# Retention state update of a two-layer decoder step: keys read in place, one head pair at a time, and the next layer's small loads issued earlier

**Profiler page.** One profiled execution on the slowest core, in us unless ns is written; L12 is line 12 of the kernel. 1 busy time (PEld: TensorE's weight loads), 2 busy tenths in 40 slices (PEclk: granted clock), 3 DMA queues, 4 the chain that ended last, 5 costly groups with the idle time before them and its releaser, 6 DMA issues.

```text
span 837.5 us, 13390 instructions
## 1 busy us (share of the span) xinstructions
PE 811.5 (97%) x5250; PEld 459.4 (55%) x5250; DVE 477.8 (57%) x1101; ACT 176.0 (21%) x361; POOL 132.6 (16%) x201
## 2 busy tenths in 40 slices
PE   7999999999999999999999999999999999999995
PEld 4664554586555545455466545547755545555452
DVE  3497788264115554467655977764611455446676
ACT  3214122311221111211221221142022111121113
POOL 0031020011121202431000400200211311115120
PEclk9999999999999999999999999999999999999999
DMA  9942973879999999999990329348799999999971
GB/s 321 321 148 122 374 186 99 290 251 393 415 416 414 414 416 413 413 400 414 348 349 6 151 107 295 106 104 332 303 406 414 417 412 418 413 414 392 414 318 61
DMA packets 91962, 259.64 MB, mean 310 GB/s; under 512 B 30764, under 2 KB 42432, under 8 KB 76218
## 3 DMA queue, kind: packets, MB, share of 16 engines
q1 hardware_dynamic: 82426, 247.01, 77.1%
q0 software_dynamic: 7680, 8.91, 3.2%
q10 hardware_dynamic: 1792, 2.84, 0.9%
HBM read 265.22 MB, written 15.18 MB: 335 GB/s over the span
## 4 chain that ended last, share of the span: by engine, by line
PE 89%; DVE 5%; issue 2%; SPq 2%; ACT 1%; DMA 1%; DVEq 0%; ACTq 0%
PE psum L1149 28%; PE psum L1172 13%; PE psum L809 13%; PE psum L749 8%; PE psum L818 7%; PE psum L1006 4%; PE psum L1201 4%; PE psum L1195 2%; PE psum L828 2%; PE psum L755 1%; PE psum L1045 1%; DMA ring<-in_w_in 1%; PE psum L1186 1%; PE psum L884 1%; PE psum L1035 1%
## 5 line engine op out<-in xcount | busy, mean ns | idle before, releaser
L1149 PE MATMUL psum<-ring,arena 128*64 128x256 f32 x1888 | 220.5, 382 | 2.7 <-issue 1.2
L1149 PEld LDWEIGHTS psum<-ring,arena 128*64 128x64 f32 x1888 | 135.5, 137 | 70.5 <-issue 12.1
L1172 PE MATMUL psum<-ring,arena 128*64 128x512 f32 x480 | 116.2, 596 | 1.7 <-issue 1.7
L809 PE MATMUL psum<-ring,uT 128*128 128x512 f32 x256 | 113.6, 596 | 0.9 <-DVE uT L1383 0.9
L1950 DVE TENSOR_TENSOR x<-x,psum 128x512 f32<-128x512 f32 x80 | 51.4, 683 | 50.3 <-PE psum L1201 45.2
L1895 DVE TENSOR_TENSOR arena<-psum,gff 128x512 f32<-128x512 f32 x64 | 43.6, 686 | 61.0 <-PE psum L749 61.0
L809 PEld LDWEIGHTS psum<-ring,uT 128*128 128x128 f32 x256 | 47.6, 190 | 55.2 <-issue 54.2
L2353 POOL DMA_INDIRECT rows<-xn_scratch,sg x32 | 33.7, 1054 | 233.7 <-PE psum L749 118.1
L2214 ACT ACTIVATE arena<-psum,sg 128x512 f32<-128x512 f32 x64 | 44.0, 687 | 114.9 <-PE psum L1172 113.0
L1903 DVE SCALAR_TENSOR_TENSOR arena<-arena,psum 128x128 f32<-128x128 f32 x64 | 18.4, 287 | 85.7 <-ACT arena L2233 72.1
L1172 PEld LDWEIGHTS psum<-ring,arena 128*64 128x64 f32 x480 | 35.4, 137 | 54.6 <-issue 52.8
(11 more groups left out here) (350 smaller groups left out, 908.9 us busy)
## 6 DMA issues: line engine op xcount, KB each, us to landing
ring<-in_moe_w SPq DMA_DIRECT2D x178, 1024.0 KB, 18.0
ring<-in_w_in SPq DMA_DIRECT2D x24, 1024.0 KB, 13.8
ring<-in_w_out SPq DMA_DIRECT2D x8, 1024.0 KB, 7.3
y_scratch<-in_w_out SPq DMA_DIRECT2D x1, 2304.0 KB, 17.8
arena<-in_state_ret SPq DMA_DIRECT2D x16, 128.0 KB, 5.9
out<-arena SPq DMA_DIRECT2D x16, 128.0 KB, 2.5
xn_scratch<-rows ACTq DMA_DIRECT2D x4, 512.0 KB, 4.5
mixT<-in_moe_w SPq DMA_DIRECT2D x2, 1024.0 KB, 4.9
```

The source lines that it names most:

```text
L809: i = pe.matmul(b, uTk[:, k, 128 * t:128 * t + 128], w[:, k, :], start=k == 0, stop=k == KT - 1)
L1149: i = pe.matmul(b[64 * j:64 * j + 64, 0:FE], xsT[:, u // 2, k, s], weight13(e, j, k), start=k == 0, stop=k == KT - 1, skip_group_check=True)
L1172: i = pe.matmul(b[64 * q:64 * q + 64, :], hT[:, q, f, :], weight2(4 * it + 2 * pair + q, f, j), start=f == 0, stop=f == 1, skip_group_chec ...
```

**Starting point.**

| what | value |
|---|---|
| three runs | 839.37, 836.45, 839.73 us; median 839.37 us |
| the profiled execution | 839.37 us, span 837.5 us |
| busy in the span: TensorE | 811.5 us (97%) |
| busy: VectorE, ScalarE, GpSimd | 477.8, 176.0, 132.6 us |
| TensorE's granted clock, mean of the span | 0.996 |
| TensorE busy from 400 to 440 us (layer boundary) | 39.23 of 40 us |
| TensorE busy from 124 to 140 us (around `su`, layer 0) | 15.11 of 16 us |
| VectorE busy from 124 to 140 us | 14.12 of 16 us |

**Reference program.**

```python
def step(S, qkv):
    qc, kc, vc = qkv
    inner = jnp.einsum('bhid,bhjd->bhij', qc, kc) * dmat
    o = jnp.einsum('bhij,bhjd->bhid', inner, vc) + jnp.einsum('bhid,bhde->bhie', qc, S) * xi[None, :, :, None]
    S_new = g_chunk[None, :, None, None] * S + jnp.einsum('bhjd,bhje->bhde', kc * zeta[None, :, :, None], vc)
    return S_new, o
...
for l in range(DEPTH):
    ...
    xs, h, ca, cb, S = layer(xs, state_lru_h[l], state_lru_conv[l], state_conv[l], state_ret[l], pos_s, l)
```

**Patch.** The values of a head pair are spread directly from where they lie (partitions 0 to 31), into a buffer of two places used in turn, and the keys are read in place by TensorE; the copies to other partitions go. The four pairs become four steps of TensorE's program, at different points: `su0` after `os`, `su1` after `ht`, `su2` and `su3` where all four were. GpSimd spreads pair 2 once pair 0 is done, and pair 3 once pair 1 is. The bank order is changed to match. Apart from that, the loads of layer 1's conv states and router weights move into the expert loop of layer 0, behind the weights of pair 13 of 16.

```diff
-    put("vmask", np.tile(s[:, None] // DT == np.arange(NB)[None, :], (4, 1)))
+    put("vmask", s[:, None] // DT == np.arange(NB)[None, :], 32)
@@ bank_plan
-             ("S1", 6), ("g1", 3), ("lnm", 7), ("to0", 0), ("xse", 1), ("xso", 5), ("os", 4), ("lnv", 7),
-             ("w00", 3), ("ht", 0), ("to1", 1), ("w01", 5), ("su0", 2), ("su1", 4), ("su2", 0), ("su3", 6), ("to2", 7)]
+             ("S1", 6), ("g1", 3), ("lnm", 7), ("to0", 0), ("xse", 1), ("xso", 5), ("os", 4), ("su0", 2), ("lnv", 7),
+             ("w00", 3), ("ht", 0), ("su1", 4), ("to1", 1), ("w01", 5), ("su2", 0), ("su3", 6), ("to2", 7)]
@@ buffers
-        Vx = rows[:, 0, :].rearrange("p (q b e) -> p q b e", q=2, b=NB)
-        k4, v4 = rows[:, 1, 0:2 * HD], rows[:, 1, 2 * HD:4 * HD]
+        Vx = rows[0:32, :, :].rearrange("p i (q b e) -> p i q b e", q=2, b=NB)
@@ sync, expert loop and after it
                     expert(l, it, b)
+                    if p == 13 and l + 1 < DEPTH:
+                        xfull(sp, "h", EARLY % 4, EARLY // 4, l)
+                        load_states(sp, l + 1)
+                        load_router(sp, l + 1)
...
                             project_in(l + 1, g)
-                        if kind == "h":
-                            load_states(sp, l + 1)
-                    load_router(sp, l + 1)
@@ tensor
-                def new_states():
-
-                    pe.wait_ge(vx_ready, l + 1)
-                    for m in range(4):
-                        b = start(l, f"su{m}")
-                        g = slice(32 * m, 32 * m + 32)
-                        for q in range(2):
-                            i = pe.matmul(b[64 * q:64 * q + 64, :], k4[g, HD * q:HD * q + HD], Vx[g, q, :, :], start=True, stop=True,
-                                          skip_group_check=True)
-                        done(i, f"su{m}")
+                def new_states(m):
+
+                    pe.wait_ge(vx_ready, 4 * l + m + 1)
+                    b = start(l, f"su{m}")
+                    for q in range(2):
+                        h = 64 * (2 * m + q)
+                        i = pe.matmul(b[64 * q:64 * q + 64, :], kr[0:32, 2, h:h + 64], Vx[:, m % 2, q, :, :], start=True, stop=True,
+                                      skip_group_check=True)
+                    done(i, f"su{m}")
...
                 done(i, "os")
+                pe.wait_ge(kz_ready, 3 * l + PLACE[2])
+                new_states(0)
                 pe.wait_ge(ln_sq, l + 1)
...
                 done(i, "ht")
+                new_states(1)
                 turn_out(1)
...
                 mixed(0, 1, (0, 1, 4, 5, 6, 7))
-                new_states()
+                new_states(2)
+                new_states(3)
                 turn_out(2)
@@ gpsimd
-                pool.wait_ge(kz_ready, 3 * l + 3)
+                vm = bc(C("vmask", 32).unsqueeze(2), [32, NB, HD])
                 for m in range(4):
-                    for src, dst in ((v, v4), (kr, k4)):
-                        own(pool.tensor_copy(dst[32 * m:32 * m + 32, :], src[0:32, 2, 2 * HD * m:2 * HD * m + 2 * HD]))
-                        own.wait()
-                vm = bc(C("vmask").unsqueeze(2), [128, NB, HD])
-                for q in range(2):
-                    i = T(Vx[:, q, :, :], bc(v4[:, HD * q:HD * q + HD].unsqueeze(1), [128, NB, HD]), vm, ALU.mult)
-                    i.then_inc(vx_ready, 1) if q else own(i)
+                    if m > 1:
+                        full(pool, l, f"su{m - 2}")
+                    for q in range(2):
+                        h = 64 * (2 * m + q)
+                        i = T(Vx[:, m % 2, q, :, :], bc(v[0:32, 2, h:h + 64].unsqueeze(1), [32, NB, HD]), vm, ALU.mult)
+                        i.then_inc(vx_ready, 1) if q else own(i)
```

**Predicted.** TensorE was taken as the bound (busy 811.5 of 837.5 us): state matmuls plus 1 to 2.4 us in all, GpSimd nothing to 0.5 us a layer, loads about nothing, the clock perhaps cancelling; forecast 840.0 us, range 836.8 to 842.8.

**Effect.** The changed kernel took 844.33 us as the median of 6 runs (843.27 to 846.38), the kernel before 839.20 us in the same comparison (836.45 to 839.95). The medians lie 5.1 us apart. The profiled execution took 842.46 us, with a span of 840.6 us.

A forecast was written before the change was run, and what follows sets the result against it.

The forecast's parts named there:

- The earlier loads bring about nothing: Layer boundary, 405 to 440 us: its chain has no DMA piece, so loading layer 1's states sooner was to gain about nothing.
- plus 0.5 to 1.2 us a layer: State matmuls on TensorE: net added time with only a pair's two heads side by side, 1 to 2.4 us in all.
- nothing to 0.5 us a layer: GpSimd: cost of replacing two wide products by eight narrow ones, four of them where VectorE is nearly full.
- Both waits should close: TensorE's waits of 0.71 us before the last pair and 0.18 us before the transposes were to go, since it arrives later.
- The clock: Granted clock 0.91 from 140 to 160 us, worth about 1.8 us, might stay at full speed and cancel the extra work.
- other side: Clock dip gone and matmuls overlapping better than counted: 837.0 us, not faster by half a per cent; chance of faster 0.05.

**Why the prediction was wrong.**

The prediction was 840.0 us, in a range of 836.8 to 842.8, with the time most likely unchanged; it was 844.33 us, 0.7% slower and above the range. The main cause is two losses of about equal size that add. One is the new way to the states: all their matmuls use one row group of the array, and GpSimd prepares a part of their input late. The other is small loads put into a stretch where the DMA engines were already full. With the states' part changed alone the kernel took 841.66 us against 839.15 (a ratio of 1.0036). With the small loads moved alone it took 842.43 us (1.0034).

- **"The earlier loads bring about nothing": this step failed, and it is half of the loss.** I looked at the place that the loads left, the layer boundary from 405 to 440 us, where TensorE waits for no DMA. I did not look at the place that they went to. There the DMA share was already 1.02 and TensorE already had waits of 0.73 and 0.47 us that the profile could put down to nothing. The 416 KB, in 400 packets of 1 KB and 128 of 128 B, took about 3.3 us of DMA time away from everything else, and TensorE's idle time from 360 to 400 us rose from 1.41 to 4.50 us. With the loads put back it was 1.16 us. Moving them 80 us sooner did not help (842.55 us): from 200 to 400 us the DMA engines are full, and at either place some 1.4 MB was displaced. I also misread the one wait of TensorE on a state load, 0.8 us: it stands at 19 us, in layer 0, on a load that the change doesn't move, so there was nothing to gain from it:

```profile
19.04 0.31 PE L749 MATMUL psum<-const,cb 32*128 32x32 f32 x2 [0.77 <-DMA xc<-in_state_conv]
```

- **The state matmuls, "plus 0.5 to 1.2 us a layer": right, towards the upper end.** The stretch from the LayerNorm mean to the last transposes went from 18.08 to 19.62 us, 1.54 us more. Of this 0.49 us is GpSimd's (the next point) and 1.05 us the matmuls'. Reading the keys where they lie puts all pairs in rows 0 to 31, so two pairs took 1.93 us where in two row groups they take 1.09 us. With TensorE's new order but the old row groups the stretch is 18.20 us, so 0.12 us is owed to the split into steps, and the remaining 0.93 us, found by subtraction, to the missing row groups. The Trainium skill, in "TensorEngine Tiling (Array Packing)", section "Tiling Modes", has four row tiles of 32 rows, each tied to its own partitions. The trace agrees: twelve matmuls of three row groups took 1.10 us together, and four in one took 1.07 us.
- **GpSimd, "nothing to 0.5 us a layer": right, at the upper end.** Two GpSimd products beside two VectorE steps made these last 1.06 and 1.41 us instead of 0.69 each. That delayed the freeing of a bank, and the second pair's matmuls waited 0.51 us for it, a wait that the old kernel did not have. With the products made about 7 us sooner the wait went, and the stretch fell by 0.49 us. The Trainium skill, in "GPSIMD Engine Reference", section "Key points", says that GpSimd contends with VectorE instructions that have two SBUF inputs. The trace agrees: the two lengthened steps are of that kind, and the reciprocal beside the next two products, with one input, took 1.94 us, as it did before.
- **"Both waits should close": right.** The waits of 0.71 and 0.18 us before the last pair and before the transposes are gone.
- **The clock: right in direction, too much was hung on it.** The fall of the clock right after the state matmuls (0.91 from 140 to 160 us) was to go and so to win back 1.8 us, as much as the extra work. The dip, 0.66 from 140 to 145 us, is absent in the profiles of all four kernels in which the waits are closed. But it is also absent in layer 1 of the kernel before, and in one of the two others that kept the waits. The means over all runs point the same way: 0.9956 to 0.9966 in the four kernels with the waits closed, 0.9924 to 0.9948 in those that kept them, where the waits for weights weigh too if the loads were moved. That the closed waits are the reason is likely and not shown. From the kernel before to the changed one the mean rose from 0.9946 (30 runs) to 0.9956 (39 runs), an estimated 0.8 us. That may be most of the difference between the 3.1 + 3.1 us in the traces and the 5.1 us measured; it could not cancel the loss.
- **The range.** Its top, 842.8 us, is the 839.4 us of before with both costs of the state part in full: 2.4 us of matmuls and 1.0 us of GpSimd. These came to 3.1 us, and with them alone the kernel stayed inside the range. What the range left out is the loads, at nothing; with some 3 us for them it would have reached 846 us. The only other side that I named was a faster one.

**What to carry to other kernels.**

A transfer that is moved should be costed where it arrives, not where it leaves: in a stretch with full DMA engines, bytes that were free elsewhere cost TensorE time, and here rows of 1 KB and less displaced about three times their own bytes, at both places in the stretch where they were put. A copy that brings operands to other partitions can look like waste and still pay, when it lets small matmuls run side by side; with the copies kept too, the split order cost only 0.12 us a layer. And when work is moved onto GpSimd late, look at what VectorE does in those microseconds.

**What the runs showed that I had not expected.**

- The price of a small load in a full stream: 416 KB in rows of 1 KB and less took an estimated 3.3 us of all DMA engines, against 1.0 us by bytes. SyncE spent 11.7 us issuing six such loads, up to 2.6 us for one, where a weight load at 322.68 us was issued in 0.33 us; no row names what the slow ones waited for.
- A delay in the weights can show as clock instead of idle time. Behind a wait of 2.06 us the granted clock was 0.90 and then 0.76, and a group of 16 matmuls took 5.35 us instead of 3.65. In another profile of the same loads the waits were 0.81, 1.41 and 2.03 us, and the clock stayed at 1.00. Idle time alone would have given two different costs for one cause.
- The kernel with the new order and the old copies was the only one below the kernel before (837.79 against 839.58 us), though its stretch is 0.12 us longer. It was made to find a cause, and its gain rests on ten runs, with an interval that nearly reaches no gain.
